# The query input of the attention layer is normed, scaled and shifted inside the value projection

**Profiler page.** The page is one execution under the profiler, slowest core; times in us unless marked ns, Lnnn a source line. Parts: engine busy times, 40 slices in busy tenths (PEclk is TensorE's granted clock), DMA queues, the critical chain, the costliest instruction groups (busy, mean ns, idle before and its releaser), DMA issues. The chain is left out here.

```text
span 1792.4 us, 25932 instructions
## 1 busy us (share of the span) xinstructions
PE 1601.7 (89%) x10492; PEld 1352.9 (75%) x10492; DVE 1118.0 (62%) x1138; ACT 966.0 (54%) x1126; POOL 92.3 (5%) x193
## 2 busy tenths in 40 slices
PE   6999899866999987987774999999999999999992
PEld 3998465665999986985564788888888888888882
DVE  3875620255444334355722788888888888888883
ACT  2554312356333345233644677777777777777773
POOL 2210100000000000000002001010101010000001
PEclk8999999978999998998886999999999999999996
DMA  9721989453553434239022999999999999999983
GB/s 314 217 71 67 358 320 377 140 142 95 142 160 110 154 117 142 95 95 380 20 84 86 336 358 372 376 365 381 360 382 361 385 354 385 367 370 361 376 307 102
DMA packets 267437, 447.45 MB, mean 250 GB/s; under 512 B 12630, under 2 KB 125471, under 8 KB 267295
## 3 DMA queue, kind: packets, MB, share of 16 engines
q1 hardware_dynamic: 261756, 428.40, 68.8%
q0 software_dynamic: 3776, 13.63, 2.1%
q10 hardware_dynamic: 1776, 3.63, 0.6%
HBM read 421.16 MB, written 24.47 MB: 249 GB/s over the span
## 5 line engine op out<-in xcount | busy, mean ns | idle before, releaser
L2534 DVE TENSOR_TENSOR w_lo_late<-raw,w_hi_late 128x2048 fp32r<-128x2048 f32 x264 | 602.9, 2291 | 110.4 <-ACT w_hi_late L2480 109.8
L2480 ACT ACTIVATE w_hi_late<-raw 128x2048 fp32r<-128x2048 f32 x264 | 506.2, 1918 | 156.1 <-PE bank L353 156.1
L351 PE MATMUL bank<-w_hi_late,hg_hi 128*128 128x512 f32 (+1 forms) x768 | 293.5, 382 | 2.5 <-DVE hg_lo L2540 2.5
L352 PE MATMUL bank<-w_lo_late,hg_hi 128*128 128x512 f32 (+1 forms) x768 | 290.6, 378 | 0.0
L353 PE MATMUL bank<-w_hi_late,hg_lo 128*128 128x512 f32 (+1 forms) x768 | 290.6, 378 | 0.0
L272 DVE TENSOR_TENSOR w_lo_main<-raw,w_hi_main 128x2048 fp32r<-128x2048 f32 (+1 forms) x50 | 112.3, 2249 | 116.8 <-ACT w_hi_main L265 116.8
L351 PEld LDWEIGHTS bank<-w_hi_late,hg_hi 128*128 128x128 f32 x768 | 145.5, 190 | 31.1 <-issue 2.9
L353 PEld LDWEIGHTS bank<-w_hi_late,hg_lo 128*128 128x128 f32 x768 | 145.4, 189 | 29.3
L352 PEld LDWEIGHTS bank<-w_lo_late,hg_hi 128*128 128x128 f32 x768 | 145.5, 190 | 28.1
L351 PE MATMUL bank<-w_hi_late,act_hi 128*128 128x512 f32 x352 | 142.1, 404 | 0.0
L353 PE MATMUL bank<-w_hi_late,act_lo 128*128 128x512 f32 x352 | 139.7, 397 | 0.0
(11 more groups left out here) (454 smaller groups left out, 2746.7 us busy)
## 6 DMA issues: line engine op xcount, KB each, us to landing
raw<-in_moe_w_gate SPq DMA_DIRECT2D x88, 1024.0 KB, 6.8
raw<-in_moe_w_up SPq DMA_DIRECT2D x88, 1024.0 KB, 7.0
raw<-in_moe_w_down SPq DMA_DIRECT2D x88, 1024.0 KB, 6.0
ada_delta<-in_ada_w SPq DMA_DIRECT2D x40, 1024.0 KB, 8.7
raw<-in_gdn_w_in SPq DMA_DIRECT2D x16, 1024.0 KB, 8.9
slot_rows_far<-zero_row SPq DMA_DIRECT2D x1, 12288.0 KB, 38.8
raw<-in_ffn_w_gate SPq DMA_DIRECT2D x22, 512.0 KB, 4.1
raw<-in_ffn_w_up SPq DMA_DIRECT2D x22, 512.0 KB, 5.3
```

The costliest lines, as they stand in the source:

```text
L351: pe.matmul(out, w_hi, x_hi, start=start, stop=False)
L352: pe.matmul(out, w_hi, x_lo, start=False, stop=False)
L2480: act.activation(k.w_hi[:, m % SPL, :], k.raw[:, m % RAW, :], ACT.Copy).then_inc(k.hi_ready, 1)
L2534: dve.tensor_tensor(k.w_lo[:, m % SPL, :], k.raw[:, m % RAW, :], k.w_hi[:, m % SPL, :], ALU.subtract).then_inc(k.raw_split, 1)
```

**Old kernel.**

| what | value |
|---|---|
| device time, median of 3 | 1796.63 us (1796.06 to 1797.16) |
| span of the profiled execution | 1792.4 us |
| PE (TensorE matmul) busy | 1601.7 us, 89% |
| DVE (VectorE) busy | 1118.0 us, 62% |
| ACT (ScalarE) busy | 966.0 us, 54% |
| PE share of the chain that ended last | 43% from L351, L352, L353 and some small lines |
| one weight slab, high half, ACT L265 | 1878 ns on average |
| one weight slab, low half, DVE L272 | 2249 ns on average |
| three evictions of a value slab, ACT L1879 | 0.92 us |
| one matmul of 128x320 in the query projection from 784.39 us on | 0.31 us |

**Task.**

```python
hk = _rmsnorm(x, p['kv_norm_g']) * (1 + sc_kv) + sh_kv
kvp = hk @ p['kv_w']
k_new = kvp[..., :FOX_W]
v_new = kvp[..., FOX_W:2 * FOX_W]
logf_new = jax.nn.log_sigmoid(kvp[..., 2 * FOX_W:] + p['kv_b_f'])
...
h = _rmsnorm(x, p['pre_mix_g'][l]) * (1 + sc_m) + sh_m
q = (h @ p['fox_w_q'][j])
```

**Change tried.** The value block is given the `Renewal` of the query projection, without its two halves. Its work is done in two stages of four tiles: ScalarE does the stages in the third and fourth slab, after the split of a slab ahead; VectorE does the first between the forget gates' sums and a weight split, and the second behind the last copy of a turn. At the head of the query block a new class makes the high and low halves only. `BY_ACT` is (0, 1, 2, 3, 4), so ScalarE scales and shifts tiles 0 to 4 and VectorE tiles 5 to 7.

```diff
+    def act_stage(self, act, stage):
+        k, sig = self.k, self.k.sig
+        if stage == 0:
+            act.wait_ge(sig["coef"].sem, self.coef0 + 1)
+        for kt in range(4 * stage, 4 * stage + 4):
+            if kt in BY_ACT:
+                act.wait_ge(sig["times"].sem, self.times0 + kt // 2 + 1)
+                for s, (c0, n) in enumerate(STREAMS):
+                    last = act.activation(k.yT[:, kt, c0:c0 + n], k.yT[:, kt, c0:c0 + n], ACT.Identity,
+                                          scale=k.coef[:, kt, s:s + 1], bias=self.shift[:, kt, s:s + 1])
+                last.then_inc(sig["by_act"].sem, 1)
+
+    def dve_stage(self, dve, stage):
+        k, sig = self.k, self.k.sig
+        run = k.dve_chain.on(dve)
+        if stage == 0:
+            run(dve.tensor_scalar(k.coef[:], self.scale, 1.0, None, ALU.add))
+            dve.tensor_tensor(k.coef[:], k.coef[:], self.gain.unsqueeze(2).to_broadcast([P, KT, 2]), ALU.mult).then_inc(sig["coef"].sem, 1)
+        rstd = self.rstd.unsqueeze(1).to_broadcast([P, 2, T])
+        for j in (2 * stage, 2 * stage + 1):
+            dve.tensor_tensor(self.two(k.yT, j), self.two(k.xT, j), rstd, ALU.mult).then_inc(sig["times"].sem, 1)
+        dve.wait_ge(sig["coef"].sem, self.coef0 + 1)
+        for kt in range(4 * stage, 4 * stage + 4):
+            if kt not in BY_ACT:
+                dve.wait_ge(sig["times"].sem, self.times0 + kt // 2 + 1)
+                for s, (c0, n) in enumerate(STREAMS):
+                    last = dve.tensor_scalar(k.yT[:, kt, c0:c0 + n], k.yT[:, kt, c0:c0 + n], k.coef[:, kt, s:s + 1],
+                                             self.shift[:, kt, s:s + 1], ALU.mult, ALU.add)
+                last.then_inc(sig["by_dve"].sem, 1)
+
+class Halves:
+    def ready(self, pe, kt):
+        pe.wait_ge(self.k.sig["lo"].sem, self.lo0 + kt + 1)
+    def act(self, act):
+        for kt in range(KT):
+            act.activation(self.hi[:, kt, :], self.src[:, kt, :], ACT.Copy).then_inc(self.k.sig["hi"].sem, 1)
+    def dve(self, dve):
+        for kt in range(KT):
+            dve.wait_ge(self.k.sig["hi"].sem, self.hi0 + kt + 1)
+            dve.tensor_tensor(self.lo[:, kt, :], self.src[:, kt, :], self.hi[:, kt, :], ALU.subtract).then_inc(self.k.sig["lo"].sem, 1)
...
@@ value_phase, scalar, in the loop over the slabs s @@
                     act.activation(lt[:], lt[:], ACT.Ln, bias=1.0).then_inc(ln_ready, 1)
+                if s >= 2:
+                    query.act_stage(act, s - 2)
             finish(n_slabs - 1)
@@ value_phase, vector @@
             last.then_inc(sums_kept, 1)
+            query.dve_stage(dve, 0)
             k.ahead_lo(dve, n0 + 3 + AHEAD)
             for n in range(4, 8):
                 copy(n)
+            query.dve_stage(dve, 1)
@@ build @@
-            value_phase(k, h_hi, h_lo, k.yT, v_new, logf, past_logf, f_cols, neg_rows, past_k, k_past, caches_in)
-            copy_phase(k, k.first["w_q"], 4, [KT], h_hi, h_lo, k.yT, scale=FD ** -0.5,
-                       renewal=Renewal(k, k.gain("pre_mix", 1), k.mod_tiles(1, SC_M), k.mod_tiles(1, SH_M), h_hi, h_lo, False, rstd_x),
+            value_phase(k, h_hi, h_lo, k.yT, v_new, logf, past_logf, f_cols, neg_rows, past_k, k_past, caches_in,
+                        Renewal(k, k.gain("pre_mix", 1), k.mod_tiles(1, SC_M), k.mod_tiles(1, SH_M), None, None, False, rstd_x))
+            copy_phase(k, k.first["w_q"], 4, [KT], h_hi, h_lo, k.yT, scale=FD ** -0.5, renewal=Halves(k, k.yT, h_hi, h_lo),
```

More of the change, by code:

```diff
@@ new lines, with __init__, pe @@
+class Halves:
+    def __init__(self, k, src, hi, lo):
+        self.k, self.src, self.hi, self.lo = k, src, hi, lo
+        self.hi0, self.lo0 = k.sig["hi"].take(KT), k.sig["lo"].take(KT)
+    def pe(self, pe):
+        pass
+    def ready(self, pe, kt):
[7 more added lines that the diff above has]
+            dve.tensor_tensor(self.lo[:, kt, :], self.src[:, kt, :], self.hi[:, kt, :], ALU.subtract).then_inc(self.k.sig["lo"].sem, 1)
@@ L1766, in _, with value_phase @@
             low(n_slabs - 1)
-def value_phase(k, h_hi, h_lo, h32, v_new, logf, past_logf, f_cols, neg_rows, past_k, k_past_t, caches_in):
+def value_phase(k, h_hi, h_lo, h32, v_new, logf, past_logf, f_cols, neg_rows, past_k, k_past_t, caches_in, query):
     nc, n0, n_slabs = k.nc, k.first["kv_w2"], 4
```

**Forecast.** VectorE and ScalarE bound the stretch before the query projection, then TensorE's own chain; 4.8 + 1.5 - 0.1 = 6.2 us, or 4.7 us without the clock, taken as 5.8 us: 1802.4 us (1799.8 to 1804.6).

**Outcome.** Run time stayed within half a per cent, up by 0.37%.

The changed kernel takes 1803.13 us, the median of 6 runs (1799.02 to 1805.08), against 1796.35 us for the kernel before, run beside it (6 runs, 1792.4 to 1800.09). The ratio is 1.0037, with a 95% interval from 1.0023 to 1.0052: 6.6 us slower, as 0.0037 of 1796.35 us. The instruction counts and the busy times of the engines are almost those of before (PE 1604.4 us, DVE 1117.6 us, ACT 966.1 us), so the time has gone into waits and a slower clock. The profiled execution has a span of 1797.3 us.

What follows compares the result with a forecast made beforehand.

Steps and rivals of the forecast that it cites:

- The stall: TensorE's seventh turn, mid-slab in the value projection: waits about 4.8 us for the fifth turn's copy to empty its bank.
- The clock: Rest of that slab: if the stall lowers TensorE's clock, the remaining 3.1 us take about 1.5 us more.
- The sum: Delay of everything behind the slab: 4.8 + 1.5 - 0.1 = 6.2 us, or 4.7 us without the clock; 5.8 us taken.
- The head: Start of the query projection: first matmul near 779.4 against 779.51 before, a gain of about 0.1 us.
- The other side: Fourth slab: ScalarE reaches the weight split in time, no stall, about 1796.4 us; within 0.2% was given 0.10.

**Why the prediction was right.**

The prediction was 1802.4 us, slower by 5.8 us; the kernel took 1803.13 us against 1796.35 us, 6.8 us more by the medians and 6.6 us by the ratio of 1.0037 (1.0023 to 1.0052). The interval of the ratio is wide, 4.1 to 9.3 us, and so the account rests on the traces. They place 6.9 us between VectorE's first read of the forget gates' sums, which both kernels do at the same point of TensorE's work, and the first matmul of the query projection. At VectorE's first copy of the key rows, some 10 us later, the delay is 6.87 us, and at the end of the span 5.9 us.

**The main cause** is the order of ScalarE's program. ScalarE's first scaling stage was put ahead of the third value slab's eviction (the copy of its result out of TensorE's banks) and of a weight split, and it waits for VectorE. The weight split began at 769.40, 6.85 us behind VectorE's first read of the gates' sums; before the change it began 1.33 us ahead of that read (762.21 against 763.54). VectorE's low half of the same weights waited 5.50 us for it; the copies that free a bank for TensorE's transposes are queued behind that low half; TensorE stood idle for 4.57 us in the middle of the fourth slab. With ScalarE's stage moved behind the split, and nothing else changed, the idle time was 0 and the kernel took 1.0001 times the time of before (0.9988 to 1.0015). With ScalarE's order left as changed and two copies put ahead of VectorE's split the idle time was 0 as well, and the kernel took 0.9993 times the time of before (0.9978 to 1.0008). Both links of the chain are thus shown.

The Trainium skill says in its page "PSUM — Partial Sum Buffer", section "Engine vs sequencer instructions", that the queues of ScalarE and VectorE are strictly first in, first out; the traces agree, with ScalarE idle ahead of the stage for 4.9 us more after the third slab's result was ready, and VectorE idle for 5.50 us with a copy ready.

**The stall** was forecast at 4.8 us from the lengths of what ScalarE and VectorE have to do one after another. The idle time measured 4.57 us. TensorE transposes four tiles of cached keys in a turn; from the start of the sixth turn to that of the seventh it is 7.27 us (767.23 to 774.50), against 2.55 us before (768.22 to 770.77), so 4.7 us longer. It was well sized because each link was taken from a row: eight activations forecast at 3.5 us took 3.41, eviction, high and low half took 0.90, 1.91 and 2.29.

**The clock** was forecast with a condition, 1.5 us if the stall lowers it. It does: the granted clock was 0.50 (1.2 GHz) from the end of the stall to the eighth turn, and the work took 4.75 us in place of 2.55. That is 2.2 us; the eighth turn's transposes slowed too, from 0.60 to 0.90 us. So the term, which covered both, measured 2.5 us in place of 1.5. Its size fits the lengths of single matmuls, 0.47 us slow against 0.31 us fast, on the last 3.1 us of the slab (an estimate: 1.6 us). But matmuls overlap, and what counts is how far apart they start: 0.21 us in place of 0.12 in this slab.

**The sum** as forecast was 4.8 + 1.5 - 0.1 = 6.2 us with the clock and 4.7 us without it, and 5.8 us, between the two, was taken. Measured in the same terms it is 4.7 + 2.5 - 0.3 = 6.9 us. The mechanism was right and each term was there; that the forecast time lies only 0.7 us from the measured median is in part luck, as the medians can't tell 5.8 us from 6.9.

The Trainium skill, in "TensorE: Matmul & The Clock Gate", section "Wait — 56ns, not 53.3ns?", gives the spacing of matmuls on the slow clock as the columns divided by 1.2 GHz: for 256 and 320 columns that makes, as an estimate from that page, 0.213 and 0.267 us. The trace agrees, with 0.21 us in the slow slab and 0.27 us at the slow head. Its rule for the fast clock, columns divided by 2.4 GHz and 2.5 ns more, makes, as an estimate, 0.109 and 0.136 us; here they stand 0.12 and 0.15 us apart, and the measurement decides.

**The head** of the query projection, where TensorE waits for its input, was forecast to gain only 0.1 us, since the second stage stands behind VectorE's last copy, which waits for TensorE's last transposes. From the start of those transposes to the first query matmul it was 6.19 us before and 6.18 us after. What the head lost in work (one half of the multiplies and part of the scaling) did shorten the time behind the last copy from 4.87 to 4.55 us, the 0.3 us of the sum above, but at the slow clock the transposes themselves took 0.90 us in place of 0.60. With ScalarE's first stage put behind its weight split and VectorE's second stage put between its copies the idle time there fell from 5.59 to 2.28 us, and the kernel took 0.9975 times the time of before (0.9959 to 0.999). So the scaling can leave the head; in the changed kernel the second half of it had only been moved to the other side of the block's boundary, still within TensorE's pause.

**The other side** of the forecast, no stall at all and a time of about 1796.4 us, would have needed ScalarE to reach the weight split in time. With the order of the change it began the split 8.2 us later than before; with its stage behind the split it was in time, and the kernel took the time of before.

**What to carry to other kernels.**

When work is brought forward into a busy phase, look at what stands behind it in each engine's program, and not only at whether the engine has idle time: an instruction that waits for a late result holds up everything behind it, and here a split that TensorE needed much later carried the delay to a copy that it needed at once. Work taken out of a pause must be done before the pause begins: here VectorE's second stage gained nothing behind the last copy, which comes only when TensorE has already run out of work, and shortened the pause by 3 us when it stood two copies earlier. Count a stall of TensorE together with the work that follows at the lowered clock, here 2.2 us on a stall of 4.6 us.

**What the runs showed that was not expected.**

TensorE's clock can fall after the pause is over. In the kernel with ScalarE's first stage behind its split and VectorE's second stage between its copies, TensorE idled 2.28 us ahead of the query projection. The first eight matmuls then ran at full clock (2.4 GHz), and at 781.25, 1.25 us after the first, they began to run at half clock (1.2 GHz). The busy times by stretch (the stretch, its length, the busy time of PE, PEld, DVE, ACT and POOL with their instruction counts, the granted clock as a share of full speed, and the DMA share and GB/s):

```profile
780.00:781.25 1.25, 1.25 (x8) 1.25 (x9) 1.25 (x4) 1.25 (x5) 0.00 (x0) 1.00 0.95 299
781.25:784.88 3.63, 3.63 (x17) 3.63 (x16) 2.54 (x5) 2.41 (x3) 0.00 (x0) 0.53 1.07 362
```

With idle times of 5.28 to 6.53 us the clock was already low at the first matmul: for 14 to 21 intervals between matmuls it stayed so, 0.27 us apart in place of 0.15. The number moved by up to 7 between kernels, 0.12 us for each, so up to 0.8 us, which swallowed a gain of 0.33 us in one kernel and half of a loss of 0.93 us in another. Each kernel has one trace, so whether the numbers belong to the kernel or to the single execution is open, and what sets them is not shown.
